# Six buffers instead of ten for the gathered rows of v, in the last group of a two-layer decoder trunk with expert retrieval

## Chip, cores and metric

One core of one Trainium2 chip. The metric is device time in microseconds of one execution, the median over several runs. All data are float32.

## The reference, cut to what matters

256 tokens of width 1024 go through two layers; each layer ends with a retrieval mixer (PEER): every token picks 128 experts (8 heads, 16 each) of 16,384, takes the dot product of its vector with the rows of u that belong to them, and adds up the rows of v of the same experts, weighted.

```python
u_sel = jnp.take(u, idx, axis=0)
act = jax.nn.gelu(jnp.einsum('thkd,td->thk', u_sel, xc).astype(F32), approximate=False)
v_sel = jnp.take(v, idx, axis=0)
return jnp.einsum('thk,thkd->td', (gate * act).astype(v.dtype), v_sel)
```

Here xc is a chunk of 128 tokens. Two layers of two chunks give four groups of 128 experts per token. All of u_sel and v_sel is fetched from memory: 4 x 128 x 2 tiles.

## The kernel before, in words

A **tile** is one gather: for expert slot n, the row of 1024 floats of each of the 128 tokens, one token per partition, 512 KB. The whole program counts tiles with n (for u) and m (for v) from 0 to N - 1 = 511; SEL = 128 tiles make a group, so the last group (layer 2, tokens 128 to 255) is 384 to 511. Each tile of u and v goes this way:

- **POOL** (L593 to L615) issues the gathers, in program order, one queue for both tables: the u tile n into `ub[n % 8]` (U_SLOTS = 8), after waiting that the dot product of tile n - 8 is done (L601); then every v tile m with m + lag(m) <= n, into `vb[m % 10]` (V_SLOTS = 10), after waiting at L613 that the sum of tile m - 10 is done (semaphore `summed`). lag(m) (L294) is 12 in the last group and falls by one for each 8 tiles from m = 472 on, to 7 at the end. So u and v gathers alternate, at each fall of the lag two v gathers follow one another, and behind the last u gather (n = 511) stand nine v gathers, 503 to 511.
- **DVE** (L1782 to L1802) waits for the landing of u tile n (L1788) and multiplies and adds it up against the tokens (L1793); ACT applies the gelu (L1360); DVE multiplies by the gate (L1465), four tiles at a time; ACT spreads each weight to a diagonal 128 x 128 matrix (L1369).
- **PE** (L1011 to L1026) waits for the landing of v tile n (L1015) and for its diagonal, and adds diagonal times tile into two accumulator banks (L1021): four matmul records a tile in the trace, two for each half of 512 columns. The last of them raises `summed`. Between tiles PE does the dense work of other stages (`behind`).
- Three tiles of the last group, 506, 508 and 509 (ON_DVE, L307), are not summed by PE but by DVE at the very end (L1805 to L1812), after its last dot product. They don't raise `summed`; `on_pe` counts around them.
- After the last sum DVE multiplies each half by the gate row and adds it to the residual (L1823, L1824), and SP stores the halves (L529, L531).

The buffers of v are ten tiles of 4 KB a partition in one tensor. Each has its own landing semaphore `v_in`, which rises by 16 at each landing. The last group has no dense work of its own: its experts are chosen by DVE in pieces, partly while its first tiles run.

What sets the order: everything is written out by hand, with the constants above; nothing is planned at build time.

```python
                    if m >= V_SLOTS:
                        eng.wait_ge(summed, m - V_SLOTS + 1)
                    gather(v_rows, m, vb[m % V_SLOTS], v_in[m % V_SLOTS])
```

Of the kernel before, what the change touches and what calls it, by code (L numbers as in the profile page):

```python
# [48 lines left out]
SEL = PR_H * PR_K  # L49
# [230 lines left out]
def network(nc, chip, a, out):  # L280
# [10 lines left out]
    V_SLOTS = 10  # L291
# [3 lines left out]
        return max(LAG, FIRST_LAG - m // 2) - max(0, m - (N - 48)) // 8  # L295
    BATCH = 4
    DIAGS = 16
    LAYERS = 2
    GROUPS = LAYERS * G
    N = GROUPS * SEL  # L300
# [8 lines left out]
    def on_pe(n):  # L309

        return n - sum(t < n for t in ON_DVE)

    u_rows = a["peer_u"].rearrange("l e d -> (l e) d")
    v_rows = a["peer_v"].rearrange("l e d -> (l e) d")
# [4 lines left out]
    with ExitStack() as ctx:  # L319
        ph = Phase(nc, ctx, "net")  # L320
        bank, pair, x = chip.bank, chip.pair, chip.x
        acc = (pair[0], pair[1])
# [5 lines left out]
        vb = [v_all[:, n * D:(n + 1) * D] for n in range(V_SLOTS)]  # L328
# [6 lines left out]
        row_ffn, row_mix = ph.sb("row_ffn", [P, D]), ph.sb("row_mix", [P, D])  # L335
        diags = ph.sb("diags", [P, DIAGS * P])
        diag = [diags[:, k * P:(k + 1) * P] for k in range(DIAGS)]
        flat = kT[:, :, :].rearrange("p h t -> p (h t)")
# [20 lines left out]
        for g in range(G):  # L359
            for n, name in enumerate(CHAIN):  # L360
# [29 lines left out]
        dot, act, w = (cols[:, n * N:(n + 1) * N] for n in range(3))  # L390
# [59 lines left out]
        v_in = [ph.sem(f"v_in{k}") for k in range(V_SLOTS)]  # L450
        copied, tok_turned, dot_done, gelu_done, w_done, diag_done, summed = (
            ph.sem(n) for n in ("x_copied", "tok_turned", "dot_done", "gelu_done", "w_done", "weight_diag_done",
                                "summed"))
# [80 lines left out]
        @block.gpsimd  # L534
        def _(eng):
            ada.load(eng, 0, 2)
            eng.memset(chip.ident[:, :], 0.0).then_inc(pool_step, 1)
            eng.memset(chip.minus_half[:, :], -0.5).then_inc(const_done, 1)
            eng.memset(chip.ones[:, :], 1.0).then_inc(const_done, 1)
            eng.memset(tri[:, :], 0.0).then_inc(pool_step, 1)  # L540
            eng.memset(mask[:, :], 0.0).then_inc(pool_step, 1)
            eng.wait_ge(pool_step, 3)
            eng.affine_select(out=chip.ident[:, :], in_=chip.ident[:, :], compare_op=ALU.not_equal, fill=1.0,
                              base=0, pattern=[[-1, P]], channel_multiplier=1).then_inc(ident_done, 1)
            ada.load(eng, 2, 14)
            eng.iota(chip.iota[:, :], [[1, P]], base=0, channel_multiplier=0,
                     allow_small_or_imprecise_dtypes=True).then_inc(const_done, 1)
            eng.affine_select(out=tri[:, :], in_=tri[:, :], compare_op=ALU.is_ge, fill=NEG, base=0,
                              pattern=[[1, P]], channel_multiplier=-1).then_inc(const_done, 1)
            eng.affine_select(out=mask[:, P:T], in_=mask[:, P:T], compare_op=ALU.is_ge, fill=-NEG, base=0,  # L550
                              pattern=[[-1, P]], channel_multiplier=1).then_inc(const_done, 1)

            def norm_root(i):
                eng.wait_ge(mean_done, i + 1)
                rsqrt(eng, chip, ss[:, i:i + 1], [P, 1]).then_inc(root_done, 1)

            def mlstm_root(g):
                eng.wait_ge(hmean, g + 1)
                rsqrt(eng, chip, rr[:, g, :], [P, ML_H]).then_inc(hroot, 1)

            eng.wait_ge(const_done, 1)
            norm_root(0)
            norm_root(1)
            ada.load(eng, 16, 37)
            mlstm_root(0)
            ada.load(eng, 53, 15)
            norm_root(2)
            ada.load(eng, 68, 9)

            def roots():  # L570
                yield 3 - POOL_SHIFT
                mlstm_root(1)
                yield 20 - POOL_SHIFT
                norm_root(3)
                for g in range(G):
                    s = START[g]
                    yield s + slower(4)
                    norm_root(NORM[1, g, 1])
                    yield s + slower(14)
                    eng.wait_ge(hmean_done, 2 * g + 1)  # L580
                    rsqrt(eng, chip, hss[:, :], [P, FX_H]).then_inc(hroot_done, 1)
                    yield s + slower(18)
                    eng.wait_ge(hmean_done, 2 * g + 2)
                    rsqrt(eng, chip, hss[:, :], [P, FX_H]).then_inc(hroot_done, 1)
                    yield s + slower(END[g]) + slower(9)
                    norm_root(NORM[1, g, 2])

            def gather(rows, n, slot, landed):
                i, k = divmod(n, PER)
                eng.indirect_dma_start(slot, None, rows,  # L590
                                       bass.IndirectOffsetOnAxis(ap=idx[:, i, k:k + 1], axis=0)).then_inc(landed, 16)

            behind = Behind(roots(), POOL_SHIFT)  # L593
            eng.wait_ge(pj.done, pj.through("o1", 1))
            m = 0
            for n in range(N + LAG):
                if n < N:
                    if n % PER == 0:
                        eng.wait_ge(idx_done, n // PER + 1)
                    if n >= U_SLOTS:  # L600
                        eng.wait_ge(dot_done, n - U_SLOTS + 1)  # L601
                    if n == 2:
                        ada.load(eng, ADA - 3, 3)
                    if n == 4:
                        eng.wait_ge(ada.added, ADA)
                    behind.upto(n)
                    gather(u_rows, n, ub[n % U_SLOTS], u_in[n % U_SLOTS])
                while m < N and m + lag(m) <= n:
                    if m == 0:
                        eng.wait_ge(pj.done, pj.through("out1", 1))  # L610
                        eng.wait_ge(y_ready, G)
                    if m >= V_SLOTS:
                        eng.wait_ge(summed, m - V_SLOTS + 1)  # L613
                    gather(v_rows, m, vb[m % V_SLOTS], v_in[m % V_SLOTS])
                    m += 1  # L615

        @block.tensor
        def _(eng):
# [18 lines left out]
            for n in range(2 * LAYERS):  # L637
                mm = eng.transpose(bank[6][:, n * P:(n + 1) * P], sk[:, n, :], chip.ident[:, :])
# [13 lines left out]
            for n in range(2):  # L652
                for c in range(DC):
                    mm = eng.matmul(bank[6][0:ML_H, n * T:(n + 1) * T], wg[:, c, n * ML_H:(n + 1) * ML_H],  # L654
                                    xT[:, :, c, :], start=(c == 0), stop=(c == DC - 1))
# [9 lines left out]
            for n, src in enumerate((ai, em)):  # L665
                for g in range(G):
                    at = 96 + (n * G + g) * ML_H
                    mm = eng.transpose(AUX[:, at:at + ML_H], src[:, g * P:(g + 1) * P], chip.ident[0:ML_H, 0:ML_H])
# [43 lines left out]
            for half in range(2):  # L712
                eng.matmul(pair[1][:, half * 512:(half + 1) * 512], chip.ones[:, :], cols[:, half * 512:(half + 1) * 512],
                           start=True, stop=False)
                mm = eng.matmul(pair[1][:, half * 512:(half + 1) * 512], chip.ones[0:1, :],
                                gate_bias[:, half * 512:(half + 1) * 512], start=False, stop=True)
# [294 lines left out]
            for n in range(N):  # L1011
                q, k = divmod(n, SEL)
                if n in ON_DVE:
                    continue
                eng.wait_ge(v_in[n % V_SLOTS], 16 * (n // V_SLOTS + 1))  # L1015
                eng.wait_ge(diag_done, on_pe(n + 1))
                if k == 0 and q >= 2:
                    eng.wait_ge(x_ffn, q - 1)
                for half in range(2):
                    at = slice(half * 512, (half + 1) * 512)  # L1020
                    mm = eng.matmul(acc[q % 2][:, at], diag[n % DIAGS][:, :], vb[n % V_SLOTS][:, at],  # L1021
                                    start=(k == 0), stop=(k == SEL - 1))
                    if n == N - 1 and half == 0:
                        mm.then_inc(left_summed, 1)
                mm.then_inc(summed, 1)
                behind.upto(n)  # L1026

        @block.scalar
        def _(eng):
# [328 lines left out]
            for b, (first, end) in enumerate(zip(EDGES, EDGES[1:])):  # L1358
# [5 lines left out]
                for n in range(first, end):  # L1364
                    if n in ON_DVE:
                        continue
                    if n >= DIAGS:
                        eng.wait_ge(summed, n - DIAGS + 1)
# [5 lines left out]
        def _(eng):  # L1374
# [407 lines left out]
            for n in range(N):  # L1782
                q, k = divmod(n, SEL)
# [19 lines left out]
            weigh(len(EDGES) - 2)  # L1803
            eng.wait_ge(w_done, len(EDGES) - 1)
            for i, n in enumerate(ON_DVE):  # L1805
                eng.wait_ge(v_in[n % V_SLOTS], 16 * (n // V_SLOTS + 1))
                tile, factor = vb[n % V_SLOTS], w[:, n:n + 1]
                if i == 0:
                    last = step(eng.tensor_scalar(B, tile, factor, None, ALU.mult))
                else:  # L1810
                    last = step(eng.scalar_tensor_tensor(out=B, in0=tile, scalar=factor, in1=B, op0=ALU.mult, op1=ALU.add))
                eng.wait_ge(dve_step, last)  # L1812
# [42 lines left out]
```

## Time and profile before

| | us |
|---|---|
| median of 3 runs | 1753.39 |
| lowest, highest of them | 1752.53, 1755.12 |
| the profiled execution, its own time | 1757.35 |
| its span, first to last instruction | 1755.6 |
| around the span in it | 1.75 |

The profiled execution is 3.96 us above the median of the runs. Over its span PE is busy 86%, POOL 62%, DVE 59% and ACT 22%, and the DMA engines move 391 GB/s on average. The granted clock of PE is 0.976 of full speed over the span, and full speed in the last group until its last microseconds. All times in rows are microseconds from the start of the span, in this one execution. Which tile a row of a gather or of a sum belongs to is not written in it: it is found by counting back from the last one, which is tile 511 (on PE without 506, 508 and 509).

### The profile page before, as it was taken

What the parts mean: (1) busy time and instruction counts of PE and PEld (TensorE: products, weight loads), DVE (VectorE), ACT (ScalarE), POOL (GpSimd) and SP (SyncE); (2) the same over time, 40 slices, a digit from 0 to 9 for tenths busy, and PEclk for the clock granted to TensorE, in tenths of its full rate; (3) what the DMA queues carried; (4) which work ended last, traced back from release to release, by engine and by line L of the source; (5) the groups of instructions that cost most, each with busy time, mean ns of one, the idle gap of its engine ahead of it and who ended that gap; (6) DMA issues with size and microseconds to landing.
All of it is one profiled execution on the core that took longest, in us unless ns stands there. A gap on an engine that the chain in (4) does not pass through costs nothing.

```text
span 1755.6 us, 13502 instructions
## 1 busy us (share of the span) xinstructions
PE 1512.6 (86%) x3940; PEld 661.1 (38%) x3940; DVE 1040.4 (59%) x2486; ACT 386.4 (22%) x962; POOL 1084.5 (62%) x1131
## 2 busy tenths in 40 slices
PE   4998959999988878999898778999989977777876
PEld 3754524443323323444343223444434322222222
DVE  6566863686665654335445788435544888644444
ACT  2232131221112123132221114114221212121111
POOL 4222576776655674647655777557755677777774
PEclk9999979999999998999999999999999999999999
DMA  9998889999999999999999999999999999999998
GB/s 373 399 393 286 291 322 400 367 407 405 405 404 404 406 410 404 400 399 407 404 403 405 409 409 406 376 403 405 408 405 404 399 393 400 386 410 409 409 409 322
DMA packets 214798, 687.12 MB, mean 391 GB/s; under 512 B 20899, under 2 KB 21573, under 8 KB 214726
## 3 DMA queue, kind: packets, MB, share of 16 engines
q0 software_dynamic: 158976, 578.88, 83.9%
q1 hardware_dynamic: 54688, 105.98, 16.0%
q10 hardware_dynamic: 1062, 1.40, 0.2%
q8 instruction: 33, 0.54, 0.1%
q14 instruction: 39, 0.32, 0.0%
HBM read 685.14 MB, written 1.05 MB: 391 GB/s over the span
## 4 chain that ended last, share of the span: by engine, by line
DMA 38%; PE 33%; POOL 16%; issue 6%; DVE 6%; ACT 1%; DVEq 0%; POOLq 0%
DMA net_u<-in_peer_u,net_cols 19%; PE pair L1021 13%; PE pair L180 13%; DMA net_v<-in_peer_v,net_cols 13%; POOL net_v L590 8%; POOL net_u L590 8%; DMA net_w<-in_kv_w 2%; DMA net_w<-in_b_w_qo 2%; DVE net_u L1793 2%; PE pair L196 2%; PE pair L203 1%; DMA net_v<-in_ada_w 1%; PE pair L622 1%; DMA net_u<-in_kv_ada_w 1%; PE pair L654 1%
## 5 line engine op out<-in xcount | busy, mean ns | idle before, releaser
L1021 PE MATMUL pair<-net_v,net_diags 128*128 128x512 f32 x2036 | 968.3, 609 | 158.7 <-DMA net_v<-in_peer_v,net_cols 158.1
L590 POOL DMA_INDIRECT net_v<-in_peer_v,net_cols x512 | 513.1, 1002 | 262.9 <-PE pair L1021 142.9
L590 POOL DMA_INDIRECT net_u<-in_peer_u,net_cols x512 | 509.0, 994 | 263.0 <-issue 120.3
L1021 PEld LDWEIGHTS pair<-net_v,net_diags 128*128 128x128 f32 x2036 | 364.8, 190 | 706.7 <-issue 353.2
L1793 DVE SCALAR_TENSOR_TENSOR net_u<-net_u,pair 128x1024 f32<-128x1024 f32 x320 | 389.1, 1219 | 352.0 <-DMA net_u<-in_peer_u,net_cols 351.5
L1369 ACT ACTIVATE net_diags<-ident,net_cols 128x128 f32<-128x128 f32 x509 | 169.5, 391 | 749.0 <-DVE net_cols L1465 749.0
L180 PE MATMUL pair<-net_w,net_work 128*128 128x512 f32 x624 | 293.7, 610 | 19.6 <-DMA net_w<-in_b_w_qo 14.3
L1793 DVE SCALAR_TENSOR_TENSOR net_u<-net_u,net_x_tok 128x1024 f32<-128x1024 f32 x192 | 233.6, 1222 | 116.6 <-DMA net_u<-in_peer_u,net_cols 116.3
L180 PEld LDWEIGHTS pair<-net_w,net_work 128*128 128x128 f32 x624 | 119.5, 195 | 164.5 <-issue 155.4
L225 POOL DMA_DIRECT2D net_u<-in_ada_w x46 | 24.7, 539 | 80.3 <-DVE net_sc L237 21.2
L1465 DVE TENSOR_TENSOR net_cols<-net_cols,net_gate 128x4 f32<-128x4 f32 (+1 forms) x124 | 19.7, 159 | 71.4 <-ACT net_cols L1360 71.4
L203 PE MATMUL pair<-net_w,silu_c 128*1 128x512 f32 x128 | 59.0, 615 | 2.5 <-ACT net_row_ffn L277 2.5
L180 PE MATMUL pair<-net_v,net_work 128*128 128x512 f32 x112 | 50.7, 612 | 1.3 <-DMA net_v<-in_a_w_out 1.3
L622 PE MATMUL pair<-ident,net_work 128*128 128x128 f32 x152 | 23.6, 308 | 23.6 <-ACT net_work L1053 23.6
L1360 ACT ACTIVATE net_cols<-net_cols 128x4 f32<-128x4 f32 (+1 forms) x124 | 25.0, 202 | 83.5 <-DVE net_u L1793 83.1
L622 PEld LDWEIGHTS pair<-ident,net_work 128*128 128x128 f32 x152 | 20.6, 161 | 34.9 <-ACT net_work L1053 27.2
L180 PEld LDWEIGHTS pair<-net_v,net_work 128*128 128x128 f32 x112 | 21.9, 198 | 27.5 <-issue 27.4
L1360 ACT ACT_TABLE_LOAD x24 | 30.8, 1283 | 0.4
L203 PEld LDWEIGHTS pair<-net_w,silu_c 128*1 128x1 f32 x128 | 10.3, 86 | 50.4 <-issue 47.1
L1793 DVE DVE_READ_ACCUMULATOR net_u<-net_u,pair 128x1 f32 x320 | 26.4, 82 | 0.0
L1153 ACT ACTIVATE net_work<-pair 128x512 f32<-128x512 f32 x16 | 9.5, 594 | 74.6 <-PE pair L180 74.6
L237 DVE SCALAR_TENSOR_TENSOR net_sc<-net_u,silu_c,net_sc 128x1024 f32<-128x1024 f32 x16 | 20.7, 1295 | 7.6 <-DMA net_u<-in_ada_w 6.7
(249 smaller groups left out, 965.5 us busy)
## 6 DMA issues: line engine op xcount, KB each, us to landing
net_w<-in_peer_wq SPq DMA_DIRECT2D x12, 2048.0 KB, 18.9
net_u<-in_ada_w POOLq DMA_DIRECT2D x46, 512.0 KB, 9.3
net_w<-in_ada_w SPq DMA_DIRECT2D x8, 2048.0 KB, 19.3
net_w<-in_kv_w SPq DMA_DIRECT2D x8, 2048.0 KB, 18.8
net_w<-in_b_w_qo SPq DMA_DIRECT2D x8, 2048.0 KB, 18.9
net_v<-in_ada_w POOLq DMA_DIRECT2D x18, 512.0 KB, 12.8
net_u<-in_kv_ada_w POOLq DMA_DIRECT2D x16, 512.0 KB, 6.9
net_u<-in_peer_u,net_cols POOLq DMA_INDIRECT x512, 16.2
```

What stands on the lines that cost most here:

```text
L180: mm = eng.matmul(out[:, :], xT[:, c * P:(c + 1) * P], w[:, c, :], start=(c == 0), stop=(c == DC - 1))
L196: mm = eng.matmul(out[:, half * T:(half + 1) * T], w[:, c, f:f + P], xT[:, :, c, :], start=(c == 0), stop=(c == DC - 1))
L203: mm = eng.matmul(out[0:1, :], column[:, c:c + 1], w[:, c, :], start=(c == 0), stop=(c == DC - 1))
L225: eng.dma_start(self.slots[self.slot_of[n]], w.rearrange("(p k) n -> p k n", k=DC)[:, k, col:col + D]).then_inc(self.loaded[self.slot_of[n ...
L237: eng.scalar_tensor_tensor(out=acc, in0=src, scalar=factor, in1=acc, op0=ALU.mult, op1=ALU.add).then_inc(self.added, 1)
L590: eng.indirect_dma_start(slot, None, rows, bass.IndirectOffsetOnAxis(ap=idx[:, i, k:k + 1], axis=0)).then_inc(landed, 16)
L622: mm = eng.transpose(dst[:, c * P:(c + 1) * P], src[:, c * P:(c + 1) * P], chip.ident[:, :])
L1021: mm = eng.matmul(acc[q % 2][:, at], diag[n % DIAGS][:, :], vb[n % V_SLOTS][:, at], start=(k == 0), stop=(k == SEL - 1))
L1360: eng.activation(act[:, first:end], dot[:, first:end], ACT.Gelu).then_inc(gelu_done, 1)
L1369: eng.activation(diag[n % DIAGS][:, :], chip.ident[:, :], ACT.Copy, scale=w[:, n:n + 1]).then_inc(diag_done, 1)
L1465: eng.tensor_tensor(w[:, cols], act[:, cols], gate[:, i, :, :].rearrange("p h k -> p (h k)")[:, k:k + end - first], ALU.mult).then_inc(w_d ...
L1793: eng.scalar_tensor_tensor(out=u, in0=u, scalar=1.0, in1=tokens[:, :], op0=ALU.mult, op1=ALU.mult, accum_out=dot[:, n:n + 1]).then_inc(dot ...
```

## The change

It replaces the modulus by a table. `v_slot[n]` is n % 10 below tile 384 and n % 6 from there on; `v_before[n]` is the last earlier tile in the same buffer, and `v_turn[n]` how many there were, for the landing semaphore. Number and kind of the instructions stay the same; only which buffer is used and the constants waited for differ.

```diff
+    LAST_V = 6
...
+    LAST = N - SEL
+    v_slot = [n % (V_SLOTS if n < LAST else LAST_V) for n in range(N)]
+    v_before, v_turn = [], []
+    for n, slot in enumerate(v_slot):
+        users = [m for m in range(n) if v_slot[m] == slot]
+        v_before.append(users[-1] if users else None)
+        v_turn.append(len(users))
...
-                    if m >= V_SLOTS:
-                        eng.wait_ge(summed, m - V_SLOTS + 1)
-                    gather(v_rows, m, vb[m % V_SLOTS], v_in[m % V_SLOTS])
+                    if v_before[m] is not None:
+                        eng.wait_ge(summed, v_before[m] + 1)
+                    gather(v_rows, m, vb[v_slot[m]], v_in[v_slot[m]])
...
-                eng.wait_ge(v_in[n % V_SLOTS], 16 * (n // V_SLOTS + 1))
+                eng.wait_ge(v_in[v_slot[n]], 16 * (v_turn[n] + 1))
...
-                    mm = eng.matmul(acc[q % 2][:, at], diag[n % DIAGS][:, :], vb[n % V_SLOTS][:, at],
+                    mm = eng.matmul(acc[q % 2][:, at], diag[n % DIAGS][:, :], vb[v_slot[n]][:, at],
...
-                eng.wait_ge(v_in[n % V_SLOTS], 16 * (n // V_SLOTS + 1))
-                tile, factor = vb[n % V_SLOTS], w[:, n:n + 1]
+                eng.wait_ge(v_in[v_slot[n]], 16 * (v_turn[n] + 1))
+                tile, factor = vb[v_slot[n]], w[:, n:n + 1]
```

The last two pairs are PE's sum and DVE's sum of its three tiles.

## Rows read from the trace of the kernel before

**Rows 1.** Windows: busy us and count by engine, granted clock, DMA share, GB/s.

```profile
1432.00:1484.00 52.00, 38.44 (x78) 12.87 (x76) 43.14 (x125) 10.95 (x28) 40.12 (x40) 1.00 1.03 409
...
1588.00:1640.00 52.00, 40.37 (x83) 13.86 (x82) 24.97 (x45) 10.20 (x28) 39.20 (x43) 1.00 1.03 409
...
1692.00:1724.00 32.00, 25.96 (x55) 9.10 (x54) 14.82 (x27) 3.26 (x12) 24.25 (x26) 1.00 1.03 410
1724.00:1735.00 11.00, 8.70 (x18) 3.06 (x19) 4.99 (x9) 2.24 (x8) 8.26 (x10) 1.00 1.03 410
```

**Rows 2.** Timeline of POOL around the first v gather of the last group.

```profile
1422.92 0.95 POOL L590 DMA_INDIRECT net_u<-in_peer_u,net_cols  x1 [0.30 <-issue]
1424.18 0.94 POOL L590 DMA_INDIRECT net_v<-in_peer_v,net_cols  x1 [0.30 <-issue]
1425.42 0.98 POOL L590 DMA_INDIRECT net_u<-in_peer_u,net_cols  x1 [0.30 <-issue]
1426.71 0.94 POOL L590 DMA_INDIRECT net_v<-in_peer_v,net_cols  x1 [0.30 <-issue]
```

**Rows 3.** Timeline of PE there: the sums of tiles 380 and 381.

```profile
1423.12 1.98 PE L1021 MATMUL pair<-net_v,net_diags 128*128 128x512 f32 x4 [0.54 <-DMA net_v<-in_peer_v,net_cols]
1425.63 1.98 PE L1021 MATMUL pair<-net_v,net_diags 128*128 128x512 f32 x4 [0.53 <-DMA net_v<-in_peer_v,net_cols]
```

**Rows 4.** L590, all gathers issued from 1422 to 1432 us.

```profile
DMA to landing us min/median/max: 9.0/9.1/10.1
```

**Rows 5.** L590, all gathers issued from 1503 to 1513 us.

```profile
DMA to landing us min/median/max: 6.4/6.5/7.4
```

**Rows 6.** L590, all gathers issued from 184 to 240 us, the program's first.

```profile
DMA to landing us min/median/max: 4.2/5.6/9.8
```

**Rows 7.** L590, all gathers issued from 1724 to 1735 us, tiles 503 to 511.

```profile
DMA to landing us min/median/max: 12.0/12.1/12.2
```

**Rows 8.** Timeline of POOL at the end: the last u gather, v 503 to 511.

```profile
1723.37 0.95 POOL L590 DMA_INDIRECT net_u<-in_peer_u,net_cols  x1 [0.30 <-issue]
1724.62 0.94 POOL L590 DMA_INDIRECT net_v<-in_peer_v,net_cols  x1 [0.30 <-issue]
1725.87 0.94 POOL L590 DMA_INDIRECT net_v<-in_peer_v,net_cols  x1 [0.30 <-PE pair L1021]
1727.12 0.94 POOL L590 DMA_INDIRECT net_v<-in_peer_v,net_cols  x1 [0.30 <-issue]
...
1733.36 0.94 POOL L590 DMA_INDIRECT net_v<-in_peer_v,net_cols  x1 [0.30 <-issue]
1734.61 0.95 POOL L590 DMA_INDIRECT net_v<-in_peer_v,net_cols  x1 [0.30 <-issue]
```

**Rows 9.** Timeline of PE at the end: the sums of tiles 498 to 511.

```profile
1723.87 1.98 PE L1021 MATMUL pair<-net_v,net_diags 128*128 128x512 f32 x4 [0.58 <-DMA net_v<-in_peer_v,net_cols]
1726.43 1.98 PE L1021 MATMUL pair<-net_v,net_diags 128*128 128x512 f32 x4 [0.58 <-DMA net_v<-in_peer_v,net_cols]
...
1734.11 1.98 PE L1021 MATMUL pair<-net_v,net_diags 128*128 128x512 f32 x4 [0.58 <-DMA net_v<-in_peer_v,net_cols]
1736.67 7.13 PE L1021 MATMUL pair<-net_v,net_diags 128*128 128x512 f32 x16 [0.58 <-DMA net_v<-in_peer_v,net_cols]
1745.56 3.70 PE L1021 MATMUL pair<-net_v,net_diags 128*128 128x512 f32 x8 [1.76 <-DMA net_v<-in_peer_v,net_cols]
```

**Rows 10.** Timeline of DVE at the end.

```profile
1743.11 2.60 DVE L1811 SCALAR_TENSOR_TENSOR net_work<-net_v,net_cols,net_work 128x1024 f32<-128x1024 f32 x2 [1.82 <-DMA net_v<-in_peer_v,net_cols]
...
1747.00 1.23 DVE L1816 TENSOR_TENSOR x_res<-x_res,net_work 128x1024 f32<-128x1024 f32 x1
1748.88 0.69 DVE L1823 TENSOR_TENSOR net_work<-pair,net_row_ffn 128x512 f32<-128x512 f32 x1 [0.65 <-PE pair L1021]
```

**Rows 11.** Timelines of PE and POOL in an earlier stage: a v gather that did wait for a sum.

```profile
449.28 5.42 PE L1021 MATMUL pair<-net_v,net_diags 128*128 128x512 f32 x12
...
451.54 0.94 POOL L590 DMA_INDIRECT net_v<-in_peer_v,net_cols  x1 [0.94 <-PE pair L1021]
```

## The prediction

> **What bounds the kernel now.** I read the windows first. In the last group the DMA engines are full (share 1.03, 409 to 410 GB/s) from 1432 us to beyond 1724 us, while PE is busy about three quarters and POOL likewise [rows 1]. At 409.6 GB/s a tile of 524,288 bytes takes 1.28 us and a pair of u and v 2.56 us. The timeline of PE says the same: before each sum it idles 0.58 us for the landing of v, and sums start 2.56 us apart [rows 9]. Next the timeline of POOL: gathers stand 1.25 us apart (0.94 to 0.95 busy, 0.30 between), a pair in 2.50 us, so POOL is a shade faster than the transfers and isn't held by anything; where it names PE as releaser the idle is still the 0.30 of every issue [rows 2, 8]. So gathers pile up ahead of the DMA engines, and the time from issue to landing grows with the pile: 6.4 to 6.5 us near 1508 us, 12.1 at the end [rows 5, 7]. That time is what a buffer must cover, so it decides what six of them cost.
>
> **The change part by part.** The tables are made at build time and the instructions are the same in kind and number: nothing there, and nothing before tile 384. What differs is the tile that each v gather waits for: m - 6 in place of m - 10 from tile 390 on, and at the seam m - 4 for tiles 384 to 387 (384 takes buffer 0, last used by 380), m - 14 for 388 and 389. Whatever waits at L613 holds back the next u gather too, since both go through POOL's one queue.
>
> *Steady stretch, 390 to 503.* v tile m may be issued once the sum of m - 6 is over. That sum starts when tile m - 6 lands, 6 x 2.56 = 15.36 us before tile m does, and takes 1.98 us; POOL starts 0.28 us after the end of a sum (the first sum of a row of three started at 449.28 and ended 1.98 later at 451.26, and the gather that waited for it started at 451.54 [rows 9, 11]). So a gather waits only if its way from issue to landing is over 15.36 - 1.98 - 0.28 = 13.1 us, and the longest is 12.2 [rows 7]. No wait, 0 us; the cover is 0.9 us at the very end and over 4 near 1430 us [rows 4]. At the falls of the lag two v gathers follow one another 1.25 apart in place of 2.50, which takes 1.25 of that cover; the tightest before the end is tile 504: issued at 1725.87, and the sum of 498 runs from 1723.87 to 1725.85 [rows 8, 9], level. Zero as well.
>
> *The seam.* Tile 384 was issued at 1424.18 [rows 2]. It will wait for the sum of 380, 1423.12 + 1.98 = 1425.10 [rows 3], plus 0.28: 1425.38, a stall of 1.2 us. Taking off the 0.30 that any issue shows anyway, of which part may overlap, it is 0.9 to 1.2 us. Tile 385 then comes at 1426.71 + 1.2 = 1427.9, and the sum of 381 ends at 1427.61, plus 0.28: level; 386 and 387 likewise. So POOL falls back once by about 1.2 us and keeps this, for it gains only 0.06 us a pair, unhindered. The DMA engines don't notice as long as the pile covers it: issue to landing there is 9.0 to 10.1 us [rows 4], and falls to 7.9 or so. The thin place is near 1508 us, where it is 6.4 [rows 5] and would be 5.2. Is that still above what a gather needs with no pile? The program's first gathers, with little ahead of them, took 4.2 at least and 5.6 in the median [rows 6]. So the cost lies between 0 (5.2 is above 4.2) and 1.2 us (if 6.4 was the floor already). I take 0.2: by the median, 5.6, four tenths would be lost; by the minimum nothing; I take half of it, since the gathers near 1508 us run beside less other traffic than the first ones did.
>
> *The tail, 505 to 511.* Here only v gathers are left and they are held to the pace of the sums. POOL comes about 1.2 us late but is overtaken by the waits. Sum ends from [rows 9]: 499 at 1728.41, 502 at 1734.11 + 1.98 = 1736.09; the row from 1736.67 holds four tiles (503, 504, 505, 507) at four matmuls each, 7.13 us, the last one longer by 0.26 than the pace, so 1.72 us a tile: 503 ends at 1738.65, 504 at 1740.37, 505 at 1742.09. With 0.28 each, gather 505 goes at 1728.69 (1.57 later than before), 508 at 1736.37, 509 at 1738.93, 510 at 1740.65 and 511 at 1742.37, in place of 1734.61 [rows 8]: 7.8 us later. Before, each landed 1.28 us behind its forerunner: DVE's tiles 508 and 509 at 1743.11 and 1744.4 [rows 10], 510 at 1745.56 [rows 9], so 511 at about 1746.8. Until 508 the pile still covers (1743.11 - 1736.37 = 6.7 us). 509 has 5.5 us, 510 has 4.9 and 511, which PE doesn't need before 1745.56 + 1.72 = 1747.28, has 4.9. Against 5.6 us needed [rows 6], 510 lands at 1746.25 and 511 at 1747.97: PE's last sum starts 0.7 us later. With 4.2 needed, the cost is 0; with 6.4 [rows 5] it is 1.5. I take 0.7, the median of gathers with an empty pile, which these are. DVE's tile 509 comes 0.1 late; DVE ends its own part at 1748.23, 0.65 before it needs PE's half [rows 10], so that is hidden. Behind the last sum nothing changes.
>
> By the Trainium skill, "DMA: Bandwidth & Descriptors", section "Anatomy of one DMA — SWDGE (gpsimd) path", a transfer issued from POOL takes about 2.0 us plus its bytes at 436 GB/s, which is an estimate of 3.2 us here behind the 0.95 of the issue, 4.15 in all; then tile 511 would land in time and the tail would cost nothing. The least latency in the trace, 4.2, agrees with it, its median doesn't.
>
> **Sum.** 0.2 + 0.7 = +0.9 us, bounds 0 and 1.2 + 1.5 = 2.7. The profiled execution would take 1757.35 + 0.9 = 1758.25. It stands 3.96 above the median of the runs, so for the median I add the difference to 1753.39: **1754.3 us**. A change of over 0.2%, 3.5 us, is about what a measurement of this kernel can tell from none; the three runs lie 2.6 us apart.
>
> **The rivals.**
> 1. *The latency is real and not a pile* (slower). Near 1430 us issue to landing stands at 9.0 to 9.1 without growing [rows 4]. If a gather beside this traffic needed all of that, the seam's 1.2 us would pass through to the end, and the tail would run on six buffers at 9.1 us each: gather 511 at 1742.37 lands at 1751.5, 4.2 us after 1747.28. Together 5.4: 1758.8. It decides from about 7.3 us of need on, where both terms together pass 3.5. For it: the standing still at 9. Against: 6.4 in the same group at 410 GB/s shortly after [rows 5], and 4.2 to 5.6 at the start [rows 6]. Chance 0.09.
> 2. *A shorter pile makes the engines faster* (faster). If the 2.56 us of a pair came from the crowd of gathers in flight, and fewer let it fall to POOL's 2.50, then about 90 pairs behind tile 420 gain 0.06 each: 5.4 us, 1748.0. For it: POOL would allow it [rows 8]. Against: the rate is 409 at a latency of 9 and 410 at 12 [rows 1, 4, 7], so the pile's length has no bearing. Chance 0.05.
> 3. *The change binds nowhere*, because POOL's slack and short latencies take up both the seam and the tail: exactly 0, 1753.4. In time it can't be told from my forecast; the trace would show it by gathers 505 to 511 without waits. As the sums end when they do, only the cost may vanish and not the waits. Chance 0.3, the forecast itself 0.56.
>
> **How the numbers follow.** Forecast and rival 3 lie within 0.2%: 0.86. Faster 0.05, slower 0.09. The range takes the bounds 0 to 2.7 on 1753.39, that is 1753.4 to 1756.1, and the spread of a median of such runs on both sides, 1.5 us: 1751.9 to 1757.6. It leaves out rivals 1 and 2.
>
> **What would show it.** In the changed kernel's profile POOL has one idle of 1.2 to 1.5 us ahead of gather 384, released by PE, none from 388 to 503, and seven at the end, so that the last gather goes at about 1742.4 us of this clock instead of 1734.6. Issue to landing falls from about 12 to 5 or 6 within these seven. PE's last row splits: 511 starts up to 0.7 us behind 510's end. DMA keeps 409 GB/s until about 1740 us. I am wrong if waits appear in the steady stretch, if the share of the DMA engines falls near 1508 us by more than before, or if 511 takes over 7 us to land.

## The result, and the profile after

The changed kernel takes 1758.50 us (median of 30 runs, 1755.77 to 1762.03), the kernel before 1755.22 in the same series of 30 (1752.50 to 1759.38). The ratio is 1.0021, with a 95% interval of 1.0015 to 1.0027: **3.7 us slower, 2.6 to 4.7** (the ratio is that of the means; the medians are 3.3 apart). Forecast were 0.9 us, and a range that ended at 1757.6. The forecast also started from 1753.39, the median of three runs, which is 1.8 us below that of the thirty.

The profiled execution of the changed kernel spans 1755.9 us, hardly more than the 1755.6 of before, because it entered the last group 2.9 us earlier by chance. So the two are compared from the first gather of the last group on, u tile 384, and not from the start of the span.

The timeline of POOL (the engine that issues the gathers) at the seam, which answers to [rows 2]:

```profile
1420.19 0.96 POOL L600 DMA_INDIRECT net_u<-in_peer_u,net_cols  x1 [0.30 <-issue]
1422.65 1.04 POOL L600 DMA_INDIRECT net_v<-in_peer_v,net_cols  x1 [1.50 <-PE pair L1031]
...
1425.24 1.01 POOL L600 DMA_INDIRECT net_v<-in_peer_v,net_cols  x1 [0.30 <-PE pair L1031]
```

Ahead of v tile 384 POOL idles 1.50 us in place of 0.30, a stall of 1.2, and the next v gathers don't wait. That is what was forecast, to the tenth.

Now what the stall comes to. First the kernel before, then the changed one: the issue of u tile 384 (timeline of POOL), and the dot product of u tile 460 (timeline of DVE).

```profile
1390.80 0.94 POOL L590 DMA_INDIRECT net_u<-in_peer_u,net_cols  x1 [7.73 <-DVE net_cols L1450]
...
1599.28 1.22 DVE L1793 SCALAR_TENSOR_TENSOR net_u<-net_u,pair 128x1024 f32<-128x1024 f32 x1 [1.34 <-DMA net_u<-in_peer_u,net_cols]
```

```profile
1387.94 0.94 POOL L600 DMA_INDIRECT net_u<-in_peer_u,net_cols  x1 [7.75 <-DVE net_cols L1460]
...
1598.45 1.22 DVE L1803 SCALAR_TENSOR_TENSOR net_u<-net_u,pair 128x1024 f32<-128x1024 f32 x1 [1.29 <-DMA net_u<-in_peer_u,net_cols]
```

From the one to the other it is 208.48 us before and 210.51 after: **2.0 us are lost here**, where 0.2 were forecast. No wait falls into this stretch but the one at the seam. Issue to landing of the gathers issued from 1480 to 1540 us, before and after:

```profile
DMA to landing us min/median/max: 6.4/7.2/10.0
```

```profile
DMA to landing us min/median/max: 5.3/6.4/8.4
```

The cover has gone down to 5.3 us. In the kernel before it was thin already, and here the prediction started from a reading that isn't so: it took the DMA engines to be full from 1432 us to beyond 1724, but [rows 1] leave out the stretch from 1484 to 1588. These are the windows of before, of the changed kernel, and of t1 below (the changed kernel without slow gathers); the last column is GB/s:

```profile
1480.00:1540.00 60.00, 45.60 (x94) 15.55 (x93) 41.80 (x113) 10.41 (x32) 46.59 (x45) 1.00 1.00 385
```

```profile
1480.00:1540.00 60.00, 43.79 (x90) 14.90 (x88) 39.46 (x101) 9.13 (x28) 46.90 (x44) 1.00 0.99 379
```

```profile
1480.00:1540.00 60.00, 45.81 (x94) 15.57 (x92) 40.61 (x104) 9.15 (x29) 45.37 (x49) 1.00 1.03 409
```

And the tail, which answers to [rows 8, 9, 10], POOL first, then the last dot product of DVE, PE's last row, and DVE's first use of the sums:

```profile
1735.09 0.95 POOL L600 DMA_INDIRECT net_v<-in_peer_v,net_cols  x1 [1.62 <-PE pair L1031]
...
1737.64 0.94 POOL L600 DMA_INDIRECT net_v<-in_peer_v,net_cols  x1 [1.60 <-PE pair L1031]
...
1739.35 0.94 POOL L600 DMA_INDIRECT net_v<-in_peer_v,net_cols  x1 [0.77 <-PE pair L1031]
1741.07 0.94 POOL L600 DMA_INDIRECT net_v<-in_peer_v,net_cols  x1 [0.77 <-PE pair L1031]
```

```profile
1734.10 1.22 DVE L1803 SCALAR_TENSOR_TENSOR net_u<-net_u,pair 128x1024 f32<-128x1024 f32 x1 [1.26 <-DMA net_u<-in_peer_u,net_cols]
...
1744.53 5.40 PE L1031 MATMUL pair<-net_v,net_diags 128*128 128x512 f32 x8 [2.02 <-DMA net_v<-in_peer_v,net_cols]
...
1749.18 0.69 DVE L1833 TENSOR_TENSOR net_work<-pair,net_row_ffn 128x512 f32<-128x512 f32 x1 [2.21 <-PE pair L1031]
```

POOL waits for the sums as forecast, ahead of tiles 505 to 511; the last gather leaves at 1741.07, and tiles 510 and 511 land 5.1 and 5.0 us after their issue. PE's last row doesn't split, as was expected of it; it starts later as a whole. And it takes **5.40 us for the eight matmuls that took 3.70 before** [rows 9]. The windows say why (after, then before; the third column from the end is the granted clock):

```profile
1746.00:1747.00 1.00, 1.00 (x3) 0.49 (x2) 0.97 (x1) 0.00 (x0) 0.00 (x0) 0.50 0.00 0
```

```profile
1746.00:1747.00 1.00, 1.00 (x4) 0.43 (x3) 0.97 (x1) 0.00 (x0) 0.00 (x0) 1.00 0.02 8
```

The granted clock is 0.50 in the one and 1.00 in the other, 1.2 and 2.4 GHz. In the changed kernel it fell at about 1745.9 us, 1.4 us into the row, after PE had stood idle for 2.0 us ahead of tile 510 where it stood 1.76 before. By the Trainium skill, "TensorE: Matmul & The Clock Gate", section "HAM oscillation — how this bites in real kernels", waits for DMA between bursts of matmuls take the clock down. The trace agrees in kind, and shows the price, 1.7 us on eight matmuls; but the waits of the page's example are longer than the 2.0 us here.

From the last dot product (1734.10) to the first use of the sums (1749.18) it is 15.08 us; before it was 1748.88 - 1735.36 = 13.52, with this row of the last dot product:

```profile
1735.36 1.22 DVE L1793 SCALAR_TENSOR_TENSOR net_u<-net_u,pair 128x1024 f32<-128x1024 f32 x1 [1.25 <-DMA net_u<-in_peer_u,net_cols]
```

So in this pair of executions 2.0 us are lost behind the seam and 1.6 in the tail.

### The profile page after: what moved, and what is told of

The parts are those of the page before. It is cut to its first block, busy times and chain, and to the rows that moved or that the text cites. A ratio compares the mean times of both kernels' runs of the same rounds, so it can differ in the third digit from the quotient of the medians.

```text
span 1755.9 us, 13502 instructions
## 1 busy us (share of the span) xinstructions
PE 1516.1 (86%) x3940; PEld 660.8 (38%) x3940; DVE 1040.0 (59%) x2486; ACT 386.3 (22%) x962; POOL 1085.5 (62%) x1131
## 4 chain that ended last, share of the span: by engine, by line
DMA 39%; PE 38%; POOL 12%; DVE 5%; issue 5%; ACT 1%; DVEq 0%; POOLq 0%
PE pair L1031 18%; DMA net_v<-in_peer_v,net_cols 17%; DMA net_u<-in_peer_u,net_cols 15%; PE pair L180 13%; POOL net_v L600 6%; POOL net_u L600 6%; DMA net_w<-in_kv_w 2%; DMA net_w<-in_b_w_qo 2%; PE pair L203 2%; DVE net_u L1803 2%; PE pair L196 2%; DMA net_v<-in_ada_w 1%; PE pair L664 1%; DMA net_u<-in_kv_ada_w 1%; DVE net_kT L237 1%
## 5 line engine op out<-in xcount | busy, mean ns | idle before, releaser
L600 POOL DMA_INDIRECT net_v<-in_peer_v,net_cols x512 | 518.5, 1013 | 266.3 <-PE pair L1031 154.6
L600 POOL DMA_INDIRECT net_u<-in_peer_u,net_cols x512 | 503.5, 983 | 268.3 <-DVE net_u L1803 121.8
```

What stands on the lines that cost most here:

```text
L600: eng.indirect_dma_start(slot, None, rows, bass.IndirectOffsetOnAxis(ap=idx[:, i, k:k + 1], axis=0)).then_inc(landed, 16)
```

## The experiments

All ratios are against runs of the kernel before on the same chip. Three numbers are read off each trace as above: from the issue of u tile 384 to the dot product of tile 460 ("to 460"); how many of POOL's gathers between v tiles 384 and 440 took over 1.2 us, where most take 0.94 ("slow"); and from the last dot product to the first use of the sums ("tail"). Each of the three comes from one execution a row; the ratios come from 6 to 30 runs.

| kernel | ratio (95% interval) | to 460 | slow | tail |
|---|---|---|---|---|
| before | 1 | 208.48 | 9 | 13.52 |
| changed | 1.0021 (1.0015 to 1.0027) | 210.51 | 11 | 15.08 |
| e1 seam wait only | 1.0010 (1.0000 to 1.0019) | 211.06 | 10 | 13.50 |
| e2 tail waits only | 1.0005 (0.9996 to 1.0014) | 208.64 | 8 | 13.94 |
| e3 six, no seam | 1.0002 (0.9992 to 1.0011) | 208.89 | 8 | 13.99 |
| e4 changed, filler | 1.0015 (1.0006 to 1.0024) | 210.51 | 11 | 14.26 |
| e5 late stall | 1.0006 (0.9997 to 1.0015) | 210.90 | 13 | 13.73 |
| e6 longer seam | 1.0032 (1.0020 to 1.0044) | 211.23 | 8 | 13.47 |
| e7 seven buffers | 1.0001 (0.9993 to 1.0010) | 208.60 | 8 | 13.56 |
| e8 before, filler | 0.9998 (0.9989 to 1.0007) | 208.55 | 8 | 13.52 |
| r1 changed | 1.0017 (1.0008 to 1.0025) | 210.19 | 10 | 16.45 |
| r2 seam wait only | 1.0013 (1.0004 to 1.0022) | 210.14 | 11 | 14.10 |
| r3 six, no seam | 1.0002 (0.9993 to 1.0012) | 209.39 | 8 | 13.92 |
| r4 changed, filler | 1.0020 (1.0012 to 1.0029) | 210.64 | 11 | 14.05 |
| s1 both waits, ten buffers | 1.0017 (1.0007 to 1.0027) | 211.64 | 11 | 14.14 |
| s2 changed, one execution | - | 210.39 | 10 | 15.91 |
| s3 changed, one execution | - | 210.67 | 12 | 15.96 |
| s4 six, no seam, one execution | - | 208.63 | 8 | 16.08 |
| t1 changed, tokens from PSUM | 1.0009 (1.0000 to 1.0018) | 208.90 | 4 | 14.04 |
| t2 before, tokens from PSUM | 1.0002 (0.9994 to 1.0011) | 208.86 | 4 | 13.47 |

**The seam and the tail apart (e1, e2, e3, r2, r3, s1).** In e1 the kernel before only waits longer at L613 for four tiles:

```diff
-                        eng.wait_ge(summed, m - V_SLOTS + 1)
+                        eng.wait_ge(summed, m - (4 if N - SEL <= m < N - SEL + 4 else V_SLOTS) + 1)
```

> The kernel before with ten buffers, where the gathers of v tiles 384 to 387 alone wait for the sum of m - 4 (a longer wait, no fewer buffers). Theory A (two places: the seam's stall of POOL is not covered and passes through the stretch near 1500 us where POOL is slow, and the tail costs the rest): +1.2 to +2.3 us against the kernel before, no PE gap added at the end. Rival B (all of the cost is at the end): 0, within 0.5 us. Rival C (six tiles in flight slow the steady stretch): 0.

```profile
1422.07 1.04 POOL L590 DMA_INDIRECT net_v<-in_peer_v,net_cols  x1 [1.50 <-PE pair L1021]
```

The timeline of POOL in e1 has the changed kernel's 1.50 us. The time rises by 0.10%, 1.7 us, and "to 460" by 2.6. e2 does the same for the last eight tiles, `m - (6 if m >= N - 8 else V_SLOTS) + 1`:

> The kernel before with ten buffers, where the gathers of v tiles 504 to 511 alone wait for the sum of m - 6. Theory A: +1.3 to +1.9 us, with PE's last tile at half the granted clock in executions where the clock falls in PE's gap before tile 510. Rival B: +3 to +4. Rival C: 0.

Up by 0.05%, 0.9 us, not clear of zero and below the +1.3 to +1.9 of theory A; the tail is 0.4 us longer and PE's clock holds. e3 has six buffers and no seam, since it uses those whose last users are oldest:

```diff
-    v_slot = [n % (V_SLOTS if n < LAST else LAST_V) for n in range(N)]
+    v_slot = [n % V_SLOTS if n < LAST else 4 + (n - LAST) % LAST_V for n in range(N)]
```

> The changed kernel with six buffers in the last group, but buffers 4 to 9, whose last users at the seam are tiles 374 to 379: every gather at the seam then waits for the sum of m - 10 as before, and from 390 on for m - 6. Theory A: the tail's part alone, +1.3 to +1.9 us, as the tail-only kernel. Rival B: +3 to +4. Rival C: +3 to +4 too, but with the tail-only kernel at 0.

It can't be told from the kernel before (1.0002, at most 1.9 us), against my 1.3 to 1.9 us. By e2 and e3, rival B (all of it at the end) and rival C (six tiles in flight are too few) are both out. The repeats:

> The changed kernel again, beside the three variants below on one chip. +3.7 us against the kernel before, within 1.5. In its trace: one idle of 1.5 us ahead of gather 384, six or more slow gathers (over 1.2 us) of POOL between v tiles 400 and 440 where the kernel before has five, and 13.9 to 15.1 us from the last dot product to the first use of the sums, the larger if PE's clock falls in the gap before tile 510.

> The seam-only kernel again: if the seam's stall and the slow gathers that it brings make the greater part, +1.7 to +2.6 us; from the first gather of the group to the issue of v tile 440 some 2 us more than the kernel before's 181.4.

> Six buffers without the seam again: only the tail's part, +0.4 us where PE's clock holds and about +1.5 where it falls, so 0 to +1.5 in the median; 180.7 to 181.4 us to the issue of v tile 440.

They say the same: seam 1.0013, no seam 1.0002, changed 1.0017. Only r1's tail, 16.45 us, lies above the 13.9 to 15.1 expected. s1 has both waits and ten buffers:

> The kernel before with ten buffers and both of the added waits: v tiles 384 to 387 wait for the sum of m - 4, tiles 504 to 511 for the sum of m - 6. If the waits at the seam and at the end are all there is to the change, it equals the changed kernel: +3.4 us, within 1.3. If they add up plainly without anything else: +1.8 (seam) and +0.4 to +1.0 (tail), so +2.2 to +2.8, and something of the changed kernel's 3.4 to 3.7 lies in the six buffers themselves.

1.0017 as well, 3.0 us (1.2 to 4.7), and its waits and its "to 460" are those of the changed kernel. So the waits account for the change, and fewer buffers as such cost nothing that shows. The interval is too wide to tell the two sums of the expectation, 2.2 to 2.8 and 3.4, apart.

**How the stall grows (e5, e6).** e5 puts the m - 4 wait at tiles 470 to 473 instead (`470 <= m < 474`).

> The kernel before with ten buffers, where v tiles 470 to 473 alone wait for the sum of m - 4: a stall of POOL of about 1.7 us near 1647 us, where issue to landing stands at 9.6 us, DVE has no routing work left and POOL's gathers all take 0.94. Theory A (a stall costs only where later slow gathers of POOL would have used up the same cover): 0, within 0.3 us between the dot products of tiles 460 and 500 in the trace. Rival (any stall of POOL goes through to the end): +1.7 us.

```profile
1648.80 0.94 POOL L590 DMA_INDIRECT net_v<-in_peer_v,net_cols  x1 [2.77 <-PE pair L1021]
...
1651.36 0.94 POOL L590 DMA_INDIRECT net_v<-in_peer_v,net_cols  x1 [0.36 <-PE pair L1021]
...
1653.92 0.94 POOL L590 DMA_INDIRECT net_v<-in_peer_v,net_cols  x1 [1.62 <-PE pair L1021]
```

The three idles are 3.85 us above 3 x 0.30, where 1.7 were expected, and issue to landing falls from 10.3 us (tile 469) to 6.7 (tile 473). From the dot product of tile 460 to that of 500 the kernel before took 106.65 us and this one 106.77: a stall three times that of the seam costs 0.1 us here, and at most 0.6 against the lowest of the other traces, 106.18. The rival's 1.7 is out. Yet its "to 460" is 2.4 us up, ahead of the stall: by chance two gathers near 1461 us took 1.46 and 1.63, together 1.2 us too long, and then 13 gathers were slow instead of 8 or 9, which looks like the seam's stall under another name. A delay costs by where it falls, then. e6 makes the seam's wait one tile longer (m - 3):

> The kernel before with ten buffers, where v tiles 384 to 387 wait for the sum of m - 3: the stall at the seam is one tile, 2.56 us, longer, 3.8 us. Theory A (the cover there is used up already, so each further us passes through): 2.5 us slower than the seam-only kernel, +4 to +5 against the kernel before, nearly all of it between tiles 420 and 440. Rival (the seam costs a fixed disturbance whatever its length): the same as the seam-only kernel, +1.7.

+5.6 us in the median (1761.3 against 1755.6 over only 6 runs), with the interval from 3.5 to 7.7; its profiled execution is one of the shortest, 1757.25 us, with only 8 slow gathers. There the stall at the seam is 3.7 us and "to 460" is 2.75 up. Not nearly all of that comes between tiles 420 and 440, as expected: 1.6 us are lost by the dot product of tile 408 already; gather 384 lands 5.2 us after its issue, so the cover at the seam itself is gone. The rival, a fixed disturbance, is out; the amount is no better known than this.

**The slow gathers: cause or mark (t1, t2).** In the kernel before, and in a late stage, a gather beside a dot product (timeline of POOL and DVE):

```profile
1501.43 1.23 DVE L1793 SCALAR_TENSOR_TENSOR net_u<-net_u,net_x_tok 128x1024 f32<-128x1024 f32 x1 [0.33 <-DMA net_u<-in_peer_u,net_cols]
1501.55 1.93 POOL L590 DMA_INDIRECT net_u<-in_peer_u,net_cols  x1 [0.31 <-issue]
...
1550.46 1.22 DVE L1793 SCALAR_TENSOR_TENSOR net_u<-net_u,pair 128x1024 f32<-128x1024 f32 x1 [1.32 <-DMA net_u<-in_peer_u,net_cols]
1551.00 0.94 POOL L590 DMA_INDIRECT net_u<-in_peer_u,net_cols  x1 [0.31 <-issue]
```

The first dot product reads its tokens from SBUF (`net_x_tok`, the first 48 tiles of a group), the second from PSUM (`pair`). The first gather starts 0.12 us into the dot product and takes 1.93; the sum is 2.05. Over the traces of all 20 executions in the table, 247 gathers of the last group took over 1.2 us. For 220 of them, which start inside a dot product of the first kind, start offset plus duration is 2.02 to 2.05 us: the gather waits until some 1.1 of the dot product's 1.22 us are over and then takes its 0.94. Of the other 27, 20 are one and the same gather in each trace, beside DVE's residual add of two SBUF operands (L1511 of the kernel before; 0.42 + 1.62 us, the same sum), 3 start at the very end of a dot product, and 4 start beside DVE's first weighting of a tile at the very end. Of 1691 gathers that start inside a dot product of the second kind none took over 0.95. By the Trainium skill, "SBUF — State Buffer", section "Who interferes with whom", a VectorE instruction with two SBUF inputs and a GpSimd instruction that reads SBUF exclude each other. The trace agrees, with up to 1.0 us a gather.

t1 and t2 let DVE's last group read PSUM from tile 408 on, where the copy is there already:

```diff
-                if k == NEAR_AT:
+                near_at = NEAR_AT if q < GROUPS - 1 else 24
+                if k == near_at:
...
-                tokens = x_tok if k < NEAR_AT else acc[(q + 1) % 2]
+                tokens = x_tok if k < near_at else acc[(q + 1) % 2]
```

> The changed kernel, where DVE's dot products of the last group take the tokens from PSUM from its tile 24 on (u tile 408) in place of 48; the copy there is made near 1446 us, before tile 408. In the traces so far every slow gather of POOL (over 1.2 us) starts while a dot product with both operands in SBUF runs, and takes 2.04 us less the time since that one's start; beside dot products with the tokens in PSUM none is over 0.95. Theory A (the seam's 1.2 us is doubled by such gathers behind tile 408): no slow gather starts beside a dot product from 408 on, the kernel comes out 1 to 2.5 us faster than the changed one, so +1.2 to +2.7 against the kernel before. Rival (the slow gathers only mark a place where the engines wait for something else): the same +3.4 as before.

> The kernel before with the same edit of DVE's token operand. Theory A: POOL has some five slow gathers fewer behind tile 408, the latency doesn't sink to 6.4 us near 1508, and the time is 0 to 1.2 us lower, as far as POOL and not the transfers set the pace there. Rival: the same as the kernel before.

Between v tiles 400 and 440 no slow gather is left, in either; four stay ahead of them. The gathers issued from 1480 to 1540 us in t1:

```profile
DMA to landing us min/median/max: 9.2/9.8/10.4
```

The pile is 9 to 10 us in place of 5.3 to 8.4, the DMA engines keep 409 GB/s there, the same stall at the seam stays in POOL's timeline (1.49 us), and "to 460" is 208.90 against 208.86 in t2: **in these traces the seam costs nothing once the slow gathers behind it are gone.** t1's remaining +0.09% (1.6 us, 0.0 to 3.2) has room for the tail's part. t2 doesn't beat the kernel before: where the cover holds, the transfers set the pace, and the slow gathers of the kernel before cost nothing that shows.

**PE's clock in the tail (e4, e8, r4, s2 to s4).** e4 and r4 put two unused matmuls in PE's gap ahead of tile 510, e8 does it in the kernel before:

```diff
                 behind.upto(n)
+                if n == N - 5:
+                    eng.wait_ge(rows.done, 3)
+                    for _ in range(2):
+                        eng.matmul(bank[4][:, 0:384], chip.ident[:, :], flat[:, 0:384], start=True, stop=True)
```

> The changed kernel with two extra matmuls (128x384, into a bank nobody reads any more) on PE behind tile 507, in the gap before tile 510 lands. They compute nothing that is used. If half of the tail's cost is PE's clock falling in that gap (the last tile took 3.4 us at half clock in place of 1.7), the kernel comes out 1 to 1.7 us faster than the changed one: +2 to +2.7 against the kernel before, and the last eight matmuls show full clock. If the clock plays no part in the medians: the same as the changed kernel, +3.7.

> The kernel before with the two unused matmuls (128x384) in PE's gap ahead of tile 510. If the clock falls in that gap in some executions of the kernel before too, its median gains 0 to 0.8 us; in the profile PE's last eight matmuls take 3.7 us. If the clock never falls there with ten buffers: 0.

> The changed kernel with the unused matmuls in PE's gap again: 0.3 to 1.5 us below the changed kernel of this call if the clock falls there in part or all of its executions; equal to it if it nearly never does. PE's last eight matmuls at full clock, 3.7 us.

PE in r4 (timeline): the filler stands between the bursts, the last row takes 3.82 us, the tail 14.05.

```profile
1741.30 1.45 PE L1040 MATMUL pair<-net_kT,ident 128*128 128x384 f32 x4
1743.64 3.82 PE L1031 MATMUL pair<-net_v,net_diags 128*128 128x512 f32 x8 [0.89 <-DMA net_v<-in_peer_v,net_cols]
```

In the medians no gain shows: r4 has 1.0020 beside r1's 1.0017 on the same chip, e4 1.0015 against the 1.0021 of the first series, and e8 0.9998. These intervals leave room for a gain of about 1 us. Three more executions were profiled:

> The changed kernel, one look at its end. If PE's clock falls in the gap before tile 510 in most executions: PE's last row takes 5.4 us for eight matmuls and the stretch from the last dot product to the first use of the sums 15 us or more. If it falls seldom: 3.7 to 4.0 and 13.9 to 14.1.

> The changed kernel, a second look at its end, with the same two outcomes: 5.4 us and 15 or more where the clock falls, 3.7 to 4.0 and 13.9 to 14.1 where it holds.

> Six buffers without the seam, one more look at its end. Two looks had the clock hold, 13.9 to 14.0 us from the last dot product to the first use of the sums. If the gap alone (about 2 us, as in the changed kernel) makes the clock fall by chance of its place in time, it can fall here too: 15 us. If something of the seam is needed: 13.9 to 14.0 again.

```profile
1743.99 5.40 PE L1031 MATMUL pair<-net_v,net_diags 128*128 128x512 f32 x8 [2.62 <-DMA net_v<-in_peer_v,net_cols]
```

That is s4, without a seam: the clock can fall there too. In s2 and s3 the row took 5.40 and 5.17 us. Of the ten profiled executions with the tail's waits and no filler (changed, r1, s2, s3, e2, e3, r3, s4, s1, t1) it fell in five, tails of 15.1 to 16.5 us, and held in five, 13.9 to 14.1. With ten buffers and no such waits at the end it held in all seven (before, e1, r2, e5, e6, t2, and e8 with the filler), 13.5 to 14.1. All four profiled executions of the changed kernel are among the falls; whether its share is really higher than in e3 isn't settled.

**A middle way (e7)**, `LAST_V = 7`:

> The changed kernel with seven buffers in place of six in the last group. At the seam no tile waits for more than the sum of m - 5, which was over in time, and at the end a gather waits for m - 7. Theory A: no idle above 0.3 us at the seam, a last gather some 1.7 us earlier than with six, 0 to +0.4 us in all, no clock fall in PE's last tile. Rival C (fewer tiles in flight cost in the steady stretch): +1 or more.

1.0001, no seam stall, tail 13.56: seven buffers are as good as ten (within 1.8 us), and no variant here beats the kernel before.

## Why the prediction was wrong, step by step

- **The steady stretch**: right. No wait between the seam and tile 504, and e3 and r3, six buffers without the seam, take 1.0002 with the tail's waits included. Its cover of "over 4 near 1430 us" holds for the median there, 9.1 us; for the longest of the same row, 10.1, it is 3.0.
- **The seam's stall**: right in size, 1.2 us, and in place.
- **What the seam costs**: wrong, and this is the step that failed. The prediction put it at 0.2 us, "by the median, 5.6, four tenths would be lost". Over the nine executions with the seam's wait (changed, e1, e4, r1, r2, r4, s1, s2, s3) "to 460" is 210.64 us in the mean, over seven without (before, e2, e3, e7, e8, r3, s4) 208.74: 1.9 us, above even the bound of 1.2. (e6, t1 and t2 change something else in this stretch. e5 is left out for its two long gathers; with it the difference is 1.6.) The medians of e1 and r2 say 1.7 and 1.9. Two things in that step were wrong. It took the DMA engines as full throughout the group, while they were down to 385 GB/s from 1480 to 1540 us in the kernel before already. And the bound assumed that POOL, once late, stays late by the same amount. But a later POOL meets DVE's dot products at other moments and has 10 to 12 slow gathers where it had 8 or 9, each up to 1 us longer: the time that its gathers take above 0.94 each, from v tile 384 to 440, is 9.4 us in the mean of the nine and 8.1 in that of the seven. The stall's 1.2 and these 1.3 make POOL 2.5 us late at v tile 440, and with the cover at 5.3 us most of it goes through. t1 shows that the slow gathers are needed for it: without them the same stall costs nothing. That the stall brings the added ones is read from these counts and from e5; no run sets their number by itself. The prediction left slow gathers out altogether.
- **The tail**: the waits came as forecast, and tiles 510 and 511 took 5.1 and 5.0 us against the assumed 5.6 (5.0 to 6.1 in the other executions with these waits). With the clock held the tail is 14.0 - 13.5 = 0.5 us longer (forecast 0.7), though r2, which has no wait there, shows 14.10 too. With the clock fallen it is 2.4 longer (mean of the five, 15.9). PE's clock wasn't in the sum at all.
- **Sum**: 1.9 for the seam, and for the tail 0.5 or 2.4, by the profiles 1.4 in the mean of both halves, make 3.3, against 3.7 (2.6 to 4.7). The split of the tail in runs without a profile is argued from ten profiles and not shown; the filler's medians, and the 0.4 to 0.9 us of e2, e3 and r3, speak rather for a small part. By the ratios alone, seam (1.8 and 2.3) and tail (0.4 to 0.9) make 2.2 to 3.2, so up to 1.5 us of the 3.7 have no sure place; the interval from 2.6 covers that.
- **The rivals**: the first (the latency is real and not a pile) named the right consequence, the stall going through to the end, for the wrong reason: gathers landed in 5.0 to 6.1 us at the end, and not in 9.1. That its 1758.8 us lies beside the measured 1758.5 is luck: it added 5.4 to a start that was 1.8 too low. The second (a shorter pile is faster) is out by e3. The third (no cost) is out.

## What to carry to other kernels

A ring of buffers that changes its size inherits, at the seam, the wait of the buffer it takes first: start with the buffers whose last users are oldest, and the stall isn't there (e3 and r3 against the changed kernel). Whether a stall of an engine that runs ahead is covered must be read at the thinnest place behind it, and with what makes that engine slow there, not at the place of the stall: 3.9 us cost 0.6 at most where gathers took 0.94 each, and 1.2 us cost 1.9 ahead of a stretch where they didn't. And at the end of a program ask what PE's clock does in each gap that gets longer.

## What had not been expected of the hardware

- A gather issued by POOL while DVE multiplies two SBUF operands waits nearly to the end of DVE's instruction: 0.94 us become up to 1.96, with offset plus duration 2.02 to 2.05 us in 220 cases. With one operand in PSUM: none of 1691.
- The rate of a pair, 2.56 us, is the same at an issue-to-landing time of 6.7 to 7 us (e5 behind its stall) and of 12 us (before, at its end), and with the last transfers alone on the queue a gather of 512 KB needs 5.0 to 6.1 us from issue to landing. By the Trainium skill, "DMA: Bandwidth & Descriptors", section "Anatomy of one DMA — SWDGE (gpsimd) path", it would be an estimate of 4.15; the measurements are above it.
- The granted clock fell to 1.2 GHz around PE's last row after idles of 2.0 to 3.0 us in five executions, and held in five others after idles of 2.0 to 2.4. After 1.7 to 1.8 us it never fell.
